# Queries and near keys as plain fp32 products, class-ordered mixtures, and a last attention in two halves, in an eight-core encoder kernel

## The chip, the cores and the metric

The kernel runs on the 8 cores of one Trainium2 chip. Each core computes 64 of the 512 tokens from its own copy of all weights; the cores exchange nothing. The engines of a core are PE (TensorE, matrix products), DVE (VectorE), ACT (ScalarE), POOL (GpSimd, unused here) and SP (SyncE, whose queue issues all transfers). The metric is the time of one execution on the device in microseconds (us), of the slowest core.

## The reference

Two layers on x (512 tokens by 1024 features), each a token mixer and a feed-forward part, both behind a norm that a conditioning vector c modulates. Layer 0 mixes by attention in three dilated groups, layer 1 by a gated convolution.

```python
mod = (silu(c) @ ada_w[i] + ada_b[i])          # shift, scale, gate, twice
h = rms_norm(x, norm_mix_g[i]) * (1 + sc1) + sh1
# layer 0: for each group g of ((128, 1), (512, 4), (2048, 16)) = (window, dilation)
qkv = (h @ w_qkv).reshape(B, S, 3, 3, 16, 64)  # groups, q/k/v, heads, head dim
q, k = rope_partial(qkv[:, :, g, 0], pos), rope_partial(qkv[:, :, g, 1], pos)
o, lse = dilated_attention(q, k, qkv[:, :, g, 2], dil, window // (2 * dil))
# the three groups are weighted by softmax over their lse, then @ w_o
# layer 1: (b * conv3(c * u)) @ w_out, where b, c, u = h @ w_in
x = x + g1 * y
x = x + g2 * swiglu_ffn(rms_norm(x, norm_ffn_g[i]) * (1 + sc2) + sh2)
```

All is fp32. `w_qkv` is 1024 x 9216, the feed-forward parts 1024 x 5632 and 2816 x 1024, `ada_w` 1024 x 6144 in each layer.

## The kernel before

**Data.** A core holds all 512 tokens, turned so that its own stand in a window: 68 columns (`OWNED`) need queries, 196 (`W0`) are near keys of the group with dilation 1, all 512 are far keys of the two other groups. Weights come as 122 slabs of 1 MB (`load_slab`, L550): 36 for queries, keys and values, 4 for the attention's output (`WO`), 33 for each feed-forward part, 16 for the convolution. The conditioning weights come as 96 blocks of 512 KB (`load_chunk`, L556); DVE multiplies each with c and sums it (`chunk`, L844). 16 of these come first, the other 80 are spread over the attention stage.

**Split products.** A weight slab that meets many columns is split on the chip: ACT casts it to a high part in reduced-precision fp32 (`highs`, L600), DVE subtracts to get a low part over the raw slab (`lows`, L836), and PE adds three products, high by high, high by low, low by high (`three`, L1190 to L1192). Slabs V1 and V2 of the values are not split; they meet PE as plain fp32.

**Quarters, tiles and slots.** The 16 heads are worked in four quarters of four. A quarter is 11 tiles (`TILES`), one to a slot: Q1, Q2, Q0 (queries of groups 1, 2, 0, tokens by features), QT (their transposes, after ACT has copied them out, L700 and L1206), V0 (near values), and K1, K0, K2 in two parts each. All tiles alternate between PSUM banks 0 and 1, and a tile waits until the tile two before it has been read. DVE then rotates each key tile and the turned queries (`rotate`, L895 to L899); far keys are written ordered by class (token modulo 4).

**Attention of a quarter** runs in the slots of the next one (`attention_slots`, `AT`): scores of two heads (`scores`, L1132), mask, exponent and normalisation on DVE and ACT, four transposes of the probabilities a head (`transpose`, L1145; copied out at L643 and L644), then 16 mixing steps (`mix`, L1161): the probabilities meet the tokens `htok`, not values, and ACT copies each step from one of two banks into `mixed` (L656), there ordered by query. The values step (`values`, L1180 and L1184) multiplies `mixed` by slabs V1 and V2. The last quarter's attention has no next quarter to run under; it follows in slots 44 to 53, until the first output product.

**Order.** Each engine's program is one written list, slot by slot; nothing reorders it. Within a slot PE does the values step, transposes, scores, mixing, then the tile; ACT its casts first, then what attention needs; DVE its subtractions, blocks and normalisations, then the rotation. SP issues strictly in order: slab n waits until slab n - 6 (same buffer) is used; blocks are issued behind the slab three ahead of theirs, and each waits until the block before it in its ring of six is consumed. From `WO` on 11 slab buffers turn (`LATER_ORDER`), since those of h, of one split and of the conditioning ring come free.

**The start.** Transfers, the norm of all tokens, then per 128 features: ACT scales and shifts x in place (L616) and casts it to `h_hi` (L619), DVE subtracts `h_lo` (L874). PE turns the tokens into `htok` in slots 0 and 1 (`turn_tokens`, L1117).

## Time and profile before

Median of three runs: 656.08 us (655.69 to 657.14). The profiled execution took 654.46 us; its span from the first to the last instruction is 652.7 us on the slowest core, 640.7 to 652.7 over the eight.

| engine | busy us | share of the span |
|---|---|---|
| PE, products | 516.7 | 79% |
| PE, loads of the stationary operand | 429.5 | 66% |
| DVE | 449.6 | 69% |
| ACT | 278.2 | 43% |
| transfers, 183 MB | mean 280 GB/s | 83.1% of 16 engines |

Busy time is a mean over stages with different limits; a stage's bound is read from its own stretch. Times in rows count from the span's start. In a row of instructions stand the start, the duration, the engine and line, output <- inputs, how many were merged, and in brackets the idle time before and what ended it. Of a product's inputs the moving operand stands first and the stationary second; the shapes after them are rows by columns of the stationary one, then of the moving one. A duration holds the way through the array, so products that follow each other start closer than that. PEclk is the granted clock of TensorE as a share of 2.4 GHz.

### The profile page before, as it was taken

How to read it: one execution, taken by the hardware profiler on the slowest of the kernel's cores; microseconds unless marked ns; L12 is line 12 of the kernel's file. 1: busy time of each engine (PE TensorE's matmuls, PEld its weight loads, DVE VectorE, ACT ScalarE, POOL GpSimd, SP SyncE). 2: the span in 40 equal slices, each digit the busy share in tenths (PEclk: the TensorE clock that was granted, in tenths of full speed). 3: DMA queues.
4: the chain of work that ended last, by engine and by line, in shares of the span. 5: the costliest groups of instructions: out<-in, count | busy, mean ns of one | idle time of the engine just before them, and what ended most of it. 6: DMA issues, size and time to landing. Idle time of an engine off the chain costs nothing.

```text
span 652.7 us, 9972 instructions; the slowest of 8 cores (640.7 to 652.7 us)
## 1 busy us (share of the span) xinstructions
PE 516.7 (79%) x4120; PEld 429.5 (66%) x4120; DVE 449.6 (69%) x658; ACT 278.2 (43%) x393; POOL 0.2 (0%) x4
## 2 busy tenths in 40 slices
PE   3127788579796796967997779899999899699863
PEld 1017677577776786766886569899965898466410
DVE  0998899998676887679874426778888897422203
ACT  4177211443432434234340565777786672223301
POOL 0000000000000000000000000000000000000000
PEclk9757797789797798988999789899999899799998
DMA  8999999996419995199954926799999999999991
GB/s 250 337 325 332 332 338 305 301 299 211 149 65 292 339 332 199 66 276 334 342 210 160 319 119 248 254 315 338 345 336 341 341 329 345 344 342 342 321 369 70
DMA packets 33479, 182.97 MB, mean 280 GB/s; under 512 B 4184, under 2 KB 4440, under 8 KB 17818
## 3 DMA queue, kind: packets, MB, share of 16 engines
q1 hardware_dynamic: 33434, 182.33, 83.1%
q8 instruction: 33, 0.54, 0.3%
q14 instruction: 12, 0.10, 0.1%
HBM read 182.05 MB, written 0.26 MB: 279 GB/s over the span
## 4 chain that ended last, share of the span: by engine, by line
PE 48%; DMA 20%; DVE 18%; ACT 7%; issue 5%; SPq 1%; DVEq 0%; ACTq 0%
DMA ada_ring<-adaw 12%; PE ps L1190 11%; PE ps L1191 10%; PE ps L1192 10%; DMA w_raw<-wstream 8%; PE ps L1286 7%; DVE ada_ring L844 5%; PE ps L1161 4%; ACT w_hi L600 4%; DVE w_lo L836 3%; PE ps L1180 2%; DVE w_raw L844 1%; ACT mixed L656 1%; DVE w_lo_more L836 1%; PE ps L1145 1%
## 5 line engine op out<-in xcount | busy, mean ns | idle before, releaser
L844 DVE CUSTOM_DVE_ANT_0 ada_ring<-ada_ring,cond,ada_bias 128x1024 f32<-128x1024 f32 x88 | 110.7, 1282 | 30.0 <-DMA ada_ring<-adaw 29.3
L836 DVE TENSOR_TENSOR w_lo<-w_raw,w_hi 128x2048 fp32r<-128x2048 f32 x44 | 100.4, 2291 | 30.8 <-ACT w_hi L600 30.5
L600 ACT CAST w_hi<-w_raw 128x2048 fp32r<-128x2048 f32 x44 | 83.6, 1909 | 81.9 <-PE ps L1192 56.6
L1190 PE MATMUL ps<-h_hi,w_hi 128*128 128x512 f32 (+1 forms) x192 | 73.5, 383 | 8.6 <-DVE rope_b L896 8.6
L1191 PE MATMUL ps<-h_hi,w_lo 128*128 128x512 f32 (+1 forms) x192 | 71.5, 372 | 0.0
L1192 PE MATMUL ps<-h_lo,w_hi 128*128 128x512 f32 (+1 forms) x192 | 71.3, 371 | 0.0
L1190 PE MATMUL ps<-w_hi,h_hi 128*68 128x256 f32 (+1 forms) x160 | 51.5, 322 | 14.1 <-DVE w_lo L836 11.0
L1161 PE MATMUL ps<-probs_t,h_by_token 128*128 128x136 f32 x256 | 42.8, 316 | 19.7 <-ACT mixed L656 18.5
L656 ACT COPY mixed<-ps 128x272 f32<-128x272 f32 x64 | 38.0, 666 | 38.0 <-PE ps L1161 37.7
L1190 PE MATMUL ps<-w_hi,act_parts 128*66 128x256 f32 x184 | 52.6, 286 | 1.8 <-DVE act_parts L1007 1.8
L1161 PEld LDWEIGHTS ps<-probs_t,h_by_token 128*128 128x128 f32 x256 | 37.3, 211 | 24.8 <-ACT mixed L656 22.7
L1191 PE MATMUL ps<-w_hi,act_parts 128*66 128x256 f32 x184 | 52.1, 283 | 0.0
L1191 PE MATMUL ps<-w_hi,h_lo 128*68 128x256 f32 (+1 forms) x160 | 49.6, 310 | 0.0
L1190 PEld LDWEIGHTS ps<-h_hi,w_hi 128*128 128x128 f32 x192 | 40.0, 208 | 14.3 <-DVE rope_b L896 9.2
L1192 PE MATMUL ps<-w_lo,h_hi 128*68 128x256 f32 (+1 forms) x160 | 49.2, 308 | 0.0
L1192 PE MATMUL ps<-w_lo,act_parts 128*66 128x256 f32 x160 | 44.8, 280 | 0.0
L1191 PEld LDWEIGHTS ps<-h_hi,w_lo 128*128 128x128 f32 x192 | 40.1, 209 | 5.1
L1192 PEld LDWEIGHTS ps<-h_lo,w_hi 128*128 128x128 f32 x192 | 39.7, 207 | 5.4
L1192 PE MATMUL ps<-w_lo_more,act_parts 128*66 128x256 f32 x144 | 41.7, 290 | 0.0
L1190 PEld LDWEIGHTS ps<-w_hi,h_hi 128*68 128x68 f32 (+1 forms) x160 | 27.7, 173 | 16.6 <-DVE w_lo L836 11.4
L836 DVE TENSOR_TENSOR w_lo_more<-w_raw_more,w_hi 128x2048 fp32r<-128x2048 f32 x14 | 31.9, 2286 | 7.5 <-ACT w_hi L600 7.5
L1190 PE MATMUL ps<-w_hi_more,act_parts 128*66 128x256 f32 x120 | 34.6, 288 | 1.8 <-DVE act_parts L1007 1.8
(144 smaller groups left out, 946.8 us busy)
## 6 DMA issues: line engine op xcount, KB each, us to landing
w_raw<-wstream SPq DMA_DIRECT2D x77, 1024.0 KB, 12.1
w_raw_more<-wstream SPq DMA_DIRECT2D x45, 1024.0 KB, 13.7
ada_ring<-adaw SPq DMA_DIRECT2D x88, 512.0 KB, 11.4
w_raw<-adaw SPq DMA_DIRECT2D x8, 512.0 KB, 18.7
x_all<-xT SPq DMA_DIRECT2D x4, 512.0 KB, 8.5
cond<-cb SPq DMA_DIRECT2D x1, 512.0 KB, 3.4
x_own<-xown SPq DMA_DIRECT2D x1, 264.0 KB
cos<-rope SPq DMA_DIRECT2D x1, 256.0 KB
```

What stands on the lines that cost most here:

```text
L600: nc.scalar.copy(hi(n, ALL), raw(n, ALL)).then_inc(hi_ready, 1)
L656: nc.scalar.copy(dst, ps[:, YBANK + i % 2, 0:2 * n].rearrange("p (r m a) -> p r m a", r=2, a=NQ)).then_inc(y_ready, 1)
L836: nc.vector.tensor_tensor(lo(n, ALL), raw(n, ALL), hi(n, ALL).bitcast(F32), ALU.subtract).then_inc(lo_ready, 1)
L844: nc.vector.tensor_tensor_reduce(ada(c), ada(c), cond[:, :], 1.0, bias[:, m:m + 1], ALU.mult, ALU.add, modv[:, m:m + 1]).then_inc(mod_read ...
L1145: last = nc.tensor.transpose(ps[0:n, PTBANK, i * P:i * P + P], probs[:, b, col:col + n], idn[:, :])
L1161: last = nc.tensor.matmul(ps[:, YBANK + i % 2, a * n:a * n + n], htok[:, r, k * P:k * P + P], PT[:, r, :, :, :].rearrange("p g h n -> p (g ...
L1180: nc.tensor.matmul(outs[b], raw(n, w), mixed[:, k, (g - 1) * QHEADS + h, 0:T], start=(g == 1 and k == 0), stop=False)
L1190: nc.tensor.matmul(out_, a_hi, b_hi, start=first, stop=False)
L1191: nc.tensor.matmul(out_, a_lo, b_hi, start=False, stop=False)
L1192: return nc.tensor.matmul(out_, a_hi, b_lo, start=False, stop=stop)
L1286: last = nc.tensor.matmul(ps[half(k % 2), f % FILL_BANKS, col:col + QF], parts[:, k, 0:m], raw(n, w), start=(k < 2), stop=(k >= KT - 2))
```

## The change

- Query tiles become plain fp32 products of the raw slab by 68 columns of a new fp32 copy of the near tokens (`hwin`, tile `h_near`), features on the partitions, all three groups in one bank (7, shared with the output). QT and ACT's copies go; one rotation reads the bank. Near keys K0 also become plain fp32 products with `hwin`.
- Splits per quarter: V0, K1, K2 (three instead of seven), at slots written by hand (`SPLIT_AHEAD`).
- Far keys are stored in token order and the scores read them with a step of four; `mixed` is stored class by class and the values step reads it by query.
- At the start ACT writes `hwin` and `h_hi` directly; DVE makes the full x for the low part; the tokens are turned in slots 4 to 7.
- A quarter has 10 tiles. The last quarter's order is Q1, Q2, Q0, K1, K0, K2 first parts, then second parts, then V0; its first two heads' scores and transposes stand in slots 37 and 39, its mixing is two halves of 16 steps of half the columns, its values step is in slot 44. Earlier quarters' values step stands in slot 9 (8 for the third) of the next quarter.
- Blocks per slot are written by hand per quarter (16, 22, 22, 20 in sum), their ring has five buffers instead of six; slab 0 is issued four blocks earlier; buffers from `WO` on come in another order.
```diff
 RING, RING_MORE = 6, 5
-LATER_ORDER = (10, 0, 1, 6, 7, 8, 9, 2, 3, 4, 5)
+LATER_ORDER = (1, 2, 0, 10, 3, 6, 7, 8, 9, 4, 5)
 HI1, HI2 = 3, 2
-ARING = 6
+ARING = 5
 HEAD_SLOTS = (2, 3, 4, 5)
...
 
-QUARTER_SLABS = (("Q", 1), ("Q", 2), ("Q", 0), ("V", 0), ("K", 1), ("K", 0), ("K", 2))
+QUERIES = (("Q", 1), ("Q", 2), ("Q", 0))
 VALUE_SLABS = (("V", 1), ("V", 2))
-TILES = (("Q", 1, 0), ("Q", 2, 0), ("Q", 0, 0), ("QT", 0, 0), ("V", 0, 0),
-         *(("K", g, pair) for g in (1, 0, 2) for pair in (0, 1)))
+QUARTER_SLABS = (*QUERIES, ("V", 0), ("K", 1), ("K", 0), ("K", 2))
+QUARTER_SLABS_LAST = (*QUERIES, ("K", 1), ("K", 0), ("K", 2))
+TILES = (*(("Q", g, 0) for _, g in QUERIES), ("V", 0, 0), *(("K", g, part) for g in (1, 0, 2) for part in (0, 1)))
+TILES_LAST = (*(("Q", g, 0) for _, g in QUERIES), *(("K", g, part) for part in (0, 1) for g in (1, 0, 2)), ("V", 0, 0))
...
+        order += [(what, g, q) for what, g in (QUARTER_SLABS_LAST if last else QUARTER_SLABS)]
         if q:
             order += [(what, g, q - 1) for what, g in VALUE_SLABS]
-    return order + [(what, g, QUARTERS - 1) for what, g in VALUE_SLABS]
+        if last:
+            order += [(what, g, q) for what, g in (("V", 0), *VALUE_SLABS)]
+    return order
...
+SPLIT_SLABS = (("V", 0), ("K", 1), ("K", 2))
+SPLITS = [n for n in range(CONV_OUT) if n >= QKV_SLABS or STREAM[n][:2] in SPLIT_SLABS]
...
-SLOT_CHUNKS = (2, 2, 2, 1, 2, 2, 2, 2, 2, 2, 1)
+SLOT_CHUNKS = ((0, 0, 1, 1, 3, 3, 1, 2, 3, 2), *((1, 0, 1, 2, 3, 4, 1, 3, 3, 4),) * 2, (1, 0, 1, 3, 2, 4, 3, 2, 4, 0))
 CHUNKS = [divmod(c, KT) for c in range(JOBS * KT)]
...
+    at = {name: {} for name in "STYOX"}
+    for k in range(KT):
+        at["X"].setdefault(4 + k // 2, []).append(k)
...
+        base, first = (q + 1) * NT, 2 * KT * q
+        if q < QUARTERS - 2:
+            s, t, o, mixes = (0, 2), (2, 2, 4, 4), 9, ((5, 6), (6, 5), (7, 5))
+        elif q == QUARTERS - 2:
+            s, t, o, mixes = (0, 2), (2, 2, 4, 4), 8, ((5, 6), (6, 6), (7, 4))
+        else:
+            s, t, o, mixes = (-3, 0), (-1, -1, 2, 2), 4, ((0, 6), (1, 10), (2, 8), (3, 8))
+        for i, slot in enumerate(s):
             at["S"].setdefault(base + slot, []).append(2 * q + i)
-        for i, slot in enumerate((1, 2, 3, 4) if last else (1, 2, 4, 5)):
+        for i, slot in enumerate(t):
             at["T"].setdefault(base + slot, []).append(QHEADS * q + i)
...
+        for slot, n in mixes:
+            at["Y"].setdefault(base + slot, []).extend(range(first, first + n))
+            first += n
+        at["O"].setdefault(base + o, []).append(q)
...
+SPLIT_AHEAD = ((1, 3, 6),) * (QUARTERS - 1) + ((1, 3, 7),)
+HIGHS_AT = {NT * q + slot: [SPLITS[3 * q + i]] for q in range(QUARTERS) for i, slot in enumerate(SPLIT_AHEAD[q])}
+HIGHS_AT |= {QKV_TILES + slot: [WO + i] for i, slot in enumerate((1, 3, 4))}
...
             for c in range(HEAD_CHUNKS):
+                if c == SLAB_0_AFTER:
+                    load_slab(0)
                 load_chunk(c)
-            load_slab(0)
...
-                nc.scalar.activation(xall[:, k, :], xall[:, k, :], ACT.Identity, bias=modv[:, SH1 + k:SH1 + k + 1],
-                                     scale=aff[:, k:k + 1]).then_inc(hall_ready, 1)
-                act.wait_ge(hall_ready, k + 1)
-                nc.scalar.copy(hh[:, k, :], xall[:, k, :]).then_inc(hhi_ready, 1)
-            highs(1)
+                shift, scale = modv[:, SH1 + k:SH1 + k + 1], aff[:, k:k + 1]
+                nc.scalar.activation(hwin[:, k, :], xall[:, k, 0:W0], ACT.Identity, bias=shift,
+                                     scale=scale).then_inc(hwin_ready, 1)
+                nc.scalar.activation(hh[:, k, :], xall[:, k, :], ACT.Identity, bias=shift, scale=scale).then_inc(hhi_ready, 1)
...
+                xk = xall[:, k, :]
                 dve.wait_ge(hhi_ready, k + 1)
+                nc.vector.tensor_scalar(xk, xk, aff[:, k:k + 1], modv[:, SH1 + k:SH1 + k + 1], ALU.mult,
+                                        ALU.add).then_inc(hall_ready, 1)
+                dve.wait_ge(hall_ready, k + 1)
                 nc.vector.tensor_tensor(hl[:, k, :], xall[:, k, :], hh[:, k, :].bitcast(F32),
                                         ALU.subtract).then_inc(hlo_dve, 1)
...
-                    to, a3, b3 = queries[:, :, :], a2, b2
-                elif g:
-                    to = K[:, part, KCOL[g]:KCOL[g] + S].rearrange("p (r i) -> p r i", r=CLASSES)
-                    a3, b3 = by_class(a), by_class(b)
+                    to = queries[:, :, :].rearrange("p i n -> p (i n)")
                 else:
-                    to, a3, b3 = K[:, part, KCOL[g]:KCOL[g] + n], a, b
+                    to = K[:, part, KCOL[g]:KCOL[g] + n]
...
                     n = PER if g else W0
                     for r in range(CLASSES):
-                        key = KCOL[g] + (r * PER if g else 0)
+                        keys = slice(KCOL[g] + r, KCOL[g] + S, CLASSES) if g else slice(KCOL[g], KCOL[g] + W0)
                         for b in (0, 1):
                             last = nc.tensor.matmul(ps[r * ROWS:r * ROWS + NQ, SBANK + b, SCOL[g]:SCOL[g] + n],
                                                     queries[half(b), 2 * i + part, r:TQ:CLASSES],
-                                                    K[half(b), part, key:key + n], start=True, stop=True)
+                                                    K[half(b), part, keys], start=True, stop=True)
                 last.then_inc(s_done, 1)
...
+                                nc.tensor.matmul(ps[half(b), OBANK, pair * TQ:pair * TQ + TQ], raw(n, w),
+                                                 mixed[:, k, :, (g - 1) * QHEADS + h, :].rearrange("p r a -> p a r"),
+                                                 start=(g == 1 and k == 0), stop=False)
...
+                if (what, g) == QUERIES[0] and q:
+                    pe.wait_ge(qk_read, rotation[(q - 1) * NT + len(QUERIES) - 1])
+                    if q >= 2:
+                        pe.wait_ge(o_ready, 2 * (q - 1))
+                if what != "Q" and bank_read[j] is not None:
+                    pe.wait_ge(*bank_read[j])
...
-                    for k in range(KT):
-                        if j == 0:
-                            pe.wait_ge(hlo_dve, k + 1)
-                        w = slice(k * QF, k * QF + QF)
-                        last = three(ps[0:TQ, bank, 0:QF], hh[:, k, OWNED], hl[:, k, OWNED], hi(n, w), lo(n, w),
-                                     k == 0, k == KT - 1)
+                    for pair in (0, 1):
+                        i = 2 * GROUP_ORDER.index(g) + pair
+                        for k in range(KT):
+                            if j == 0:
+                                pe.wait_ge(hwin_ready, k + 1)
+                            w = slice(k * QF + pair * P, k * QF + pair * P + P)
+                            last = nc.tensor.matmul(ps[:, bank, i * TQ:i * TQ + TQ], raw(n, w), hwin[:, k, OWNED],
+                                                    start=(k == 0), stop=(k == KT - 1))
...
-                        t = slice(0, KLEN[g])
-                        last = three(ps[:, bank, t], hi(n, w), lo(n, w), hh[:, k, t], hl[:, k, t], k == 0, k == KT - 1)
+                        if g:
+                            last = three(ps[:, bank, :], hi(n, w), lo(n, w), hh[:, k, :], hl[:, k, :],
+                                         k == 0, k == KT - 1)
+                        else:
+                            last = nc.tensor.matmul(ps[:, bank, 0:W0], raw(n, w), hwin[:, k, :], start=(k == 0),
+                                                    stop=(k == KT - 1))
                 last.then_inc(tile_done, 1)
```

## Rows read from the trace of the kernel before

**Rows 1.** The page: GB/s in 40 equal slices; transfers issued (count, KB, us to landing).
```profile
GB/s 250 337 325 332 332 338 305 301 299 211 149 65 292 339 332 199 66 276 334 342 210 160 319 119 248 254 315 338 345 336 341 341 329 345 344 342 342 321 369 70
...
w_raw<-wstream SPq DMA_DIRECT2D x77, 1024.0 KB, 12.1
...
ada_ring<-adaw SPq DMA_DIRECT2D x88, 512.0 KB, 11.4
```

**Rows 2.** Busy time by stretch: us, busy PE, PEld, DVE, ACT, POOL, clock, transfers.
```profile
0.00:52.50 52.50, 13.16 (x32) 6.51 (x32) 36.22 (x56) 23.73 (x30) 0.20 (x4) 0.72 0.95 306
52.50:114.90 62.40, 53.05 (x286) 47.08 (x286) 56.00 (x78) 18.83 (x20) 0.00 (x0) 0.82 0.97 325
114.90:198.30 83.40, 65.12 (x597) 58.72 (x602) 67.93 (x110) 31.96 (x47) 0.00 (x0) 0.90 0.64 206
198.30:280.90 82.60, 66.92 (x596) 60.20 (x596) 63.16 (x107) 29.15 (x47) 0.00 (x0) 0.88 0.72 242
280.90:353.30 72.40, 61.87 (x593) 55.55 (x591) 58.08 (x104) 23.48 (x44) 0.00 (x0) 0.95 0.79 266
353.30:395.00 41.70, 28.58 (x346) 24.07 (x343) 12.68 (x32) 21.79 (x44) 0.00 (x0) 0.80 0.63 213
395.00:553.00 158.00, 152.94 (x1157) 138.09 (x1155) 130.20 (x131) 106.63 (x112) 0.00 (x0) 0.98 0.96 326
553.00:652.00 99.00, 75.03 (x536) 39.31 (x536) 25.31 (x49) 22.62 (x51) 0.00 (x0) 0.93 0.87 301
```

**Rows 3.** The chain of waits: start, us, what; its last wait.
```profile
609.57 31.48 DMA w_raw<-wstream
```

**Rows 4.** SP's queue in order of time: start, us for all, line, transfers issued.
```profile
243.59 11.03 SPq L556 DMA_DIRECT2D ada_ring<-adaw  x3
254.66 22.29 SPq L550 DMA_DIRECT2D w_raw<-wstream  x3
...
348.26 0.33 SPq L550 DMA_DIRECT2D w_raw_more<-wstream  x1
...
355.48 39.80 SPq L550 DMA_DIRECT2D w_raw<-wstream  x4
```

**Rows 5.** Groups by line and shape: busy us, mean ns of one, idle before.
```profile
L844 DVE CUSTOM_DVE_ANT_0 ada_ring<-ada_ring,cond,ada_bias 128x1024 f32<-128x1024 f32 x88 | 110.7, 1282 | 30.0 <-DMA ada_ring<-adaw 29.3
L836 DVE TENSOR_TENSOR w_lo<-w_raw,w_hi 128x2048 fp32r<-128x2048 f32 x44 | 100.4, 2291 | 30.8 <-ACT w_hi L600 30.5
...
L656 ACT COPY mixed<-ps 128x272 f32<-128x272 f32 x64 | 38.0, 666 | 38.0 <-PE ps L1161 37.7
...
L899 DVE TENSOR_TENSOR keys<-rope_a,rope_b 128x512 f32<-128x512 f32 x16 | 17.4, 1087 | 0.5
...
L898 DVE TENSOR_TENSOR rope_b<-rope_b,sin 128x512 f32<-128x512 f32 x16 | 11.1, 693 | 0.5
```

**Rows 6.** PE in order of time, merged: start, us, line, product, count, idle before.
```profile
65.84 0.57 PE L1206 MATMUL ps<-ident,queries_by_token 68*128 68x68 f32 x6 [0.55 <-ACT queries_by_token L700]
66.22 0.34 PE L1190 MATMUL ps<-w_hi,h_hi 128*98 128x256 f32 x1
...
71.77 0.28 PE L1192 MATMUL ps<-w_lo,h_hi 128*98 128x256 f32 x1
...
193.91 2.09 PE L1180 MATMUL ps<-mixed,w_raw 128*64 128x66 f32 x64
...
198.26 1.05 PE L1132 MATMUL ps<-keys,queries 64*17 64x128 f32 x48
...
239.96 0.48 PE L1190 MATMUL ps<-h_hi,w_hi 128*128 128x512 f32 x1
...
245.53 1.09 PE L1161 MATMUL ps<-probs_t,h_by_token 128*128 128x136 f32 x8
...
258.99 0.34 PE L1190 MATMUL ps<-h_hi,w_hi 128*128 128x196 f32 x1
...
261.74 1.11 PE L1161 MATMUL ps<-probs_t,h_by_token 128*128 128x136 f32 x8
```

319 lines of the change are left out of this document (143 added, 176 removed).

## The prediction

> **What bounds the kernel now.** I read the page first: its row of moved bytes by slice [rows 1]. After the first slice it is 299 to 338 GB/s up to the ninth, falls to between 65 and 211 in eight slices from the tenth to the twenty-fourth, and stays above 315 from the twenty-seventh on, bar the last. Almost every byte is loaded once, so each hole is time. Next the busy times by stage [rows 2], cut where the scores that open a quarter begin. The reader is to see three kinds of stage. Up to 114.9 us transfers run at 306 to 325 GB/s: the head and quarter 0. From 114.9 to 395 us nothing is full: quarters 1 to 3 take 83.4, 82.6 and 72.4 us with PE (TensorE) busy 62 to 67, DVE (VectorE) 58 to 68 and transfers at 206 to 266 GB/s, and the last quarter's attention then runs alone for 41.7 us, to 395. From 395 to 553 us PE is busy 153 of 158 us. At the end the chain of waits stands 31.48 us on weights [rows 3]. So the middle is bound by waits passed from engine to engine, and what follows starts when attention ends. The SP queue in order of time [rows 4] shows why the holes arise: three slabs took 22.29 us to issue from 254.66 on, because their buffers held slabs not yet used.
>
> **What the change does, by engine, for one quarter with another quarter's attention in it.**
>
> *Queries.* Now 3 tiles of 24 products; the split V tile has the same 256 moving columns and its 48 products start from 66.22 to 71.77 us [rows 6], 47 steps of 118 ns, so a query tile is 2.8 us. Six transposes follow, and ACT (ScalarE) copies between. After: 3 tiles of 16 fp32 products, 128 stationary by 68 moving columns. An fp32 product is two records: 32 products of the values step show as x64 [rows 6]. Nearest row: the six transposes of the queries, also 128 by 68, start at 65.84 and the next tile at 66.22, 63 ns each. So 32 x 63 ns = 2.0 us a tile. Upper bound: the mixing step, 128 by 136, eight records in 1.09 us, 136 ns each, 4.4 us a tile. I take 2.0, the row of the same shape: 6.1 us instead of 8.5 + 0.4.
> The Trainium skill (page "TensorE: Matmul & The Clock Gate", section "LDWEIGHTS (loading the stationary operand)") says that a load takes its columns over 1.2 GHz, an estimate of 107 ns here, which the 63 ns of the row do not bear out. By it the three tiles are 10.2 us; that is a rival below.
>
> *Near keys.* 24 split products take 2.75 us now (258.99 to 261.74). After: 16 records of 196 columns; at the mixing step's 136 ns per 136 columns that is 3.1 us, at the transposes' 63 ns per 68 columns 2.9. I take 3.0.
>
> *PE's sum.* 6.1 (queries) + 5.7 (V) + 4 x 5.57 (far keys, 239.96 to 245.53) + 6.0 (near keys) + 16 x 0.55 (mixing) + 4.35 (values, 193.91 to 198.26) + 2.1 (scores) + about 2.4 (transposes, left as they are) = 57.5 us [rows 6]. At the granted clock of 0.95 of the last quarter [rows 2] this is 60.5 us.
>
> *Reads that become strided.* Scores read keys every fourth column, and the values step reads the mixture class by class; no moving operand in the trace is read so. Bounds: nothing, or the ratio that DVE shows between the class-ordered key sum and a straight product of that size, 1087 to 693 ns [rows 5], 1.57 times: 0.57 x (2.1 + 4.35) = 3.7 us a quarter. I take nothing in the sum, as DVE is another engine, and keep 3.7 for the range; DVE itself gains 0.39 us on each of four key sums.
> The Trainium skill (page "SBUF — State Buffer", section "Door 1: The DMA port swizzle") says that each access which leaves a 16-byte line pays a penalty, and fp32 at a step of four does so at every element. The trace agrees on DVE by the 1.57 just read; for PE no run shows it, and the sum by that ratio would be 61.2 us.
>
> *VectorE.* Quarter 2 has it busy 63.2 us [rows 2]. Four of seven low-part subtractions go (4 x 2.29), the key sums give 1.6, two conditioning products of 1.28 come [rows 5] (22 instead of 20 a quarter, as quarter 0 gets 16): 55 us. *ScalarE* loses four casts and three query copies; the mixture copy, 666 ns into a strided target, becomes a straight one, between 0.33 (half) and 0.67 us; even 0.67 is beside the next tile. It was never busy over 32 us of a quarter.
>
> *Transfers.* Per quarter 9 slabs and 22 conditioning blocks of the sizes of [rows 1]: 9 x 1.049 + 22 x 0.524 = 21.0 MB, at 338 GB/s 62.0 us. They are now the longest sum, ahead of PE's 60.5. The stalls that go are PE's wait for query copies and ACT's casts standing ahead of mixture copies; late next is the third slab of a quarter's start, V0, issued only when the last key tile is done, and the blocks that DVE takes before each rotation. The busiest engine now lacks 10.5 us of the last quarter's length (72.4 - 61.9); I give half, 5. **A quarter: 67 us.**
>
> *Start.* Up to quarter 0's last block 30.8 MB are to land (12 MB of head: inputs, tables, 16 blocks; 10 slabs; 16 blocks). 16.1 have landed at 52.5 us; the other 14.7 at 325 GB/s [rows 2] take 45, so 98 us, and with the last product and rotation the quarter ends at 100 instead of 114.9. Beside it, hidden: eight scale-and-shift passes move to DVE (0.69 each by the straight row, 5.5 us) while slabs 2 to 4 land, and 32 transposes of tokens with 8 copies move from the front to slots 4 to 7, 1 us of PE each; uncovered they would cost 9 us once. Slab 0 issued four blocks earlier delays those blocks by 3 us, behind DVE's own work on earlier ones.
>
> *New waits.* A quarter's first query tile waits for the rotation of the last queries and for the low parts of the output two quarters back, as both use bank 7; behind it stands all of PE. The low parts come on DVE after slot 9's blocks, a microsecond before they are wanted; if they are late, PE waits what the block is late, and that is in the 5 us. The others (ACT on mixtures before overwriting probabilities, SP on output products) were there in another form.
>
> *The last attention.* Its first scores and two transposes move under the last key and V tiles. Left: scores 1, gate spreads 1, 32 half mixtures at half of 0.55, 9, two transposes 1.2 with 3 of cast and gate copies ahead of their evacuation on ACT, values 4.35, copies 1, handovers 1.5: 22 us instead of 41.
>
> *After it.* Buffers are ordered so that nine slabs can load before the last output product, as now nine do (issues from 348.26, [rows 4]). Their 28 us fit between the output slots' release, some 27 us before attention ends, and that end. So the stage from 395 on starts in the same state and keeps its length. Memory placement and the gates' new address cost nothing: they add no instruction.
>
> **The sum.** 100 + 3 x 67 + 22 = 323 us for the end of attention, instead of 395 [rows 2]. The shift is -72. The profiled run took 654.46 us for a span of 652.7; the 1.8 around it stay, and the median of the runs is 656.08, 1.6 above. From the median: **584 us**, own range 572 to 596 (quarters of 63 to 71).
>
> **Rivals.**
> *Covered transfers.* Nothing but bytes counts: quarters of 62, start 99, tail 18: 303, a shift of -92, 564. For it: slices at 332 to 345 GB/s wherever buffers are free. Against: slabs still wait for slots. Chance 0.15.
> *The pace stays.* Waits form anew, quarters keep 83.4, 82.6, 72.4, and only start and tail gain: 100 + 238 + 22 = 360, -35, 621. For it: quarter 3 lacked no byte rate in its first half and yet took 72. Against: the sums of PE, DVE and ACT all fall. 0.17.
> *The first weights come late.* With five instead of nine slabs loaded when attention ends, 4 x 3.1 us are missing: 596. For it: SP issues in order, behind blocks. 0.07.
> *Loads of stationary operands pace the queries.* At the 136 ns bound PE's quarter is 57.5 + 7.0 = 64.5, at 0.95 68, with 5 of waits 73, end of attention 341: 602. This is the rule of the Trainium skill's TensorE page at a row's price; at the page's own 107 ns it would be 593. 0.05.
> *Slower: the ring of five.* Blocks have five buffers instead of six, and SP, in order, holds slabs behind a block that waits for DVE; three blocks took 11.03 us to issue from 243.59 on [rows 4]. If each five blocks wait a whole landing (11.4 us, [rows 1]), a product 1.3 and a rotation 3, 22 of them take 69 us, and nine slabs in series 28: 97 a quarter, end of attention 413, +18, 674. It decides from quarters of 91 us on. Against: five blocks hold 7.8 us of transfers, more than the 5 that DVE spends between them. 0.04.
> *It does nothing*, because new waits eat exactly the gain: 656. 0.02.
>
> **How the numbers follow.** The forecast itself has 0.5. The range 563 to 622 takes in the covered transfers, the late weights, the query loads and the pace that stays; what is left out is about 0.1. Under 0.2% cannot be told from no change. Faster by more: 0.94; within: 0.02; slower: 0.04.
>
> **What would show it.** Bytes by slice without holes up to about 300 us; the second quarter's scores near 100 us and then every 67; records of a query tile 63 ns apart (136 would be the loads); scores of one pair still 1.05 us (1.65 would be the stride); the first output projection near 323 us and the conv and second feed-forward stages unchanged in length. Wrong would be: quarters over 75 us with idle transfers, or an attention end that moves while the end of the kernel does not.

## The result and the profile after

The changed kernel took 623.81 us (623.40 to 624.78, 4 runs) where the kernel before, on the same chip, took 656.08 (655.69 to 657.14, 3 of 4 runs): a ratio of 0.951, 95% interval 0.949 to 0.953. In some executions, of either kernel and of those below, two cores of a die or more are granted less clock (in the changed kernel a mean of about 0.88, where the others have 0.92 to 0.93) and end later, so times, ratios and lengths are taken from executions and cores without that, whose number stands beside them. The prediction of 584 was 40 us too low, and the time lies 2 us above its range. Of the shift of 72 us it named, 32 came.

The page of the changed kernel, its slowest core (5), with the bytes by slice that answer to [rows 1]; then two groups of its part 5, the queries and the copies of the mixtures (busy us, mean ns of one, idle before; 32 of the 80 copies are of half size):

```profile
span 622.4 us, 10184 instructions; the slowest of 8 cores (614.4 to 622.4 us)
...
PE 539.6 (87%) x4192; PEld 451.6 (73%) x4192; DVE 411.7 (66%) x650; ACT 233.8 (38%) x381; POOL 0.2 (0%) x4
...
GB/s 220 343 331 326 331 325 269 329 315 276 271 236 331 333 251 231 314 325 325 242 320 290 1 236 193 329 317 345 338 345 337 332 331 344 338 339 342 327 361 69
...
L1220 PE MATMUL ps<-h_near,w_raw 128*128 128x68 f32 x384 | 57.2, 318 | 21.2 <-DMA w_raw<-wstream 16.4
...
L682 ACT COPY mixed<-ps 128x272 f32<-128x272 f32 (+1 forms) x80 | 27.3, 341 | 63.2 <-PE ps L1170 61.5
```

Busy times by stage, as in [rows 2], cut where scores open a quarter (103.39, 171.71, 245.21, 320.54), at the first output product (359.70) and at the conv output:

```profile
52.50:103.39 50.89, 50.17 (x266) 45.68 (x265) 40.54 (x67) 11.66 (x13) 0.00 (x0) 0.86 0.99 313
103.39:171.71 68.32, 66.14 (x592) 58.84 (x592) 57.42 (x110) 17.66 (x40) 0.00 (x0) 1.00 0.92 295
171.71:245.21 73.50, 68.52 (x593) 60.45 (x592) 55.27 (x106) 17.76 (x40) 0.00 (x0) 0.95 0.87 287
245.21:320.54 75.33, 70.50 (x650) 61.63 (x649) 57.69 (x117) 19.85 (x47) 0.00 (x0) 0.95 0.89 294
320.54:359.70 39.16, 34.84 (x345) 32.90 (x344) 7.06 (x12) 16.25 (x45) 0.00 (x0) 0.78 0.47 168
359.70:522.68 162.98, 155.44 (x1168) 140.25 (x1166) 133.21 (x135) 109.14 (x117) 0.00 (x0) 0.97 0.93 316
522.68:622.40 99.72, 74.44 (x534) 38.81 (x534) 25.02 (x48) 22.59 (x51) 0.00 (x0) 0.94 0.88 299
```

In quarters 1 to 3 the holes are mostly gone: their transfers went from 206 to 266 GB/s to 287 to 295. One hole is deeper, under the last attention: a slice of 1 GB/s, and 168 GB/s over that stretch where [rows 2] has 213. And in quarter 1 PE is busy 66.14 of 68.32 us at the full granted clock, 1.00: its sum seems to pace, which the experiments test, and it is not the 57.5 us of the prediction. Against the forecast, quarter 0 ends 3.4 us late, the three quarters take 217 us instead of 201, the last attention 39.2 instead of 22, and what follows it some 4 us more than before: 41 us in this profile, 40 in the medians.

PE in order of time, with the records that answer to [rows 6] (start, us, line, product, count, idle before):

```profile
103.39 1.48 PE L1145 MATMUL ps<-keys,queries 64*17 64x128 f32 x48 [0.22 <-DVE keys L917]
104.79 7.36 PE L1220 MATMUL ps<-h_near,w_raw 128*128 128x68 f32 x64
...
115.33 3.79 PE L1220 MATMUL ps<-h_near,w_raw 128*128 128x68 f32 x32
...
157.82 4.00 PE L1186 MATMUL ps<-mixed,w_raw 128*64 128x68 f32 x64
...
335.86 0.63 PE L1158 MATMUL ps<-ident,probs 128*128 128x128 f32 x4 [3.25 <-ACT probs_t_near L665]
337.14 13.93 PE L1170 MATMUL ps<-probs_t,h_by_token 128*128 128x68 f32 x64 [0.66 <-ACT probs_t_near L665]
...
364.67 0.48 PE L1198 MATMUL ps<-w_hi,act_parts 128*66 128x256 f32 x1 [2.62 <-DVE act_parts L944]
```

Each line is one step of the prediction. A query tile is 32 records in 3.6 us, 112 ns apart, where 63 was taken. The values of a pair, read class by class, take 4.0 us where [rows 6] has 2.09 for straight ones. The scores of a pair last 1.48 us where they lasted 1.05. Sixteen half mixtures (64 records) stand for 13.93 us behind a wait of 3.25, and the granted clock there is 0.50, the lower of its two levels. And 5 us after the first output product PE waits 2.62 us for the low parts of the last output.

### The profile page after: what moved, and what is told of

Its sections match the earlier page's. It is cut to its first block, busy times and chain, and to the rows that moved or that the text cites. A ratio compares the mean times of both kernels' runs of the same rounds, so it can differ in the third digit from the quotient of the medians.

```text
span 622.4 us, 10184 instructions; the slowest of 8 cores (614.4 to 622.4 us)
## 1 busy us (share of the span) xinstructions
PE 539.6 (87%) x4192; PEld 451.6 (73%) x4192; DVE 411.7 (66%) x650; ACT 233.8 (38%) x381; POOL 0.2 (0%) x4
## 4 chain that ended last, share of the span: by engine, by line
PE 69%; DVE 12%; DMA 10%; ACT 5%; issue 2%; SPq 1%; DVEq 0%; ACTq 0%
PE ps L1198 12%; PE ps L1200 12%; PE ps L1199 12%; PE ps L1170 8%; PE ps L1295 8%; DMA ada_ring<-adaw 5%; PE ps L1186 5%; DMA w_raw<-wstream 5%; PE ps L1220 5%; PE ps L1238 3%; DVE ada_ring L859 2%; DVE w_lo L851 2%; ACT w_hi L621 2%; DVE w_raw L859 2%; PE ps L1158 1%
## 5 line engine op out<-in xcount | busy, mean ns | idle before, releaser
L851 DVE TENSOR_TENSOR w_lo<-w_raw,w_hi 128x2048 fp32r<-128x2048 f32 x30 | 68.6, 2290 | 44.5 <-ACT w_hi L621 44.3
L1220 PE MATMUL ps<-h_near,w_raw 128*128 128x68 f32 x384 | 57.2, 318 | 21.2 <-DMA w_raw<-wstream 16.4
L1220 PEld LDWEIGHTS ps<-h_near,w_raw 128*128 128x128 f32 x384 | 55.0, 231 | 25.7 <-issue 19.8
L1170 PE MATMUL ps<-probs_t,h_by_token 128*128 128x136 f32 (+1 forms) x320 | 50.4, 311 | 2.5 <-ACT probs_t_near L665 0.7
L1198 PE MATMUL ps<-h_hi,w_hi 128*128 128x512 f32 x128 | 51.5, 402 | 0.5 <-DVE rope_b L914 0.5
L1200 PE MATMUL ps<-h_lo,w_hi 128*128 128x512 f32 x128 | 50.0, 391 | 0.0
L1199 PE MATMUL ps<-h_hi,w_lo 128*128 128x512 f32 x128 | 49.8, 389 | 0.0
L1198 PE MATMUL ps<-w_hi_more,act_parts 128*66 128x256 f32 x120 | 34.5, 288 | 1.8 <-DVE act_parts L1019 1.8
L1199 PE MATMUL ps<-w_hi_more,act_parts 128*66 128x256 f32 x120 | 34.2, 285 | 0.0
L1186 PE MATMUL ps<-mixed,w_raw 128*64 128x68 f32 x512 | 32.0, 296 | 0.4 <-ACT mixed L682 0.4
L1186 PEld LDWEIGHTS ps<-mixed,w_raw 128*64 128x64 f32 x512 | 30.1, 156 | 1.5 <-issue 0.9
```

Source lines behind the costliest of these rows:

```text
L851: nc.vector.tensor_tensor(lo(n, ALL), raw(n, ALL), hi(n, ALL).bitcast(F32), ALU.subtract).then_inc(lo_ready, 1)
L1170: last = nc.tensor.matmul(ps[:, YBANK + i % 2, a * n:a * n + n], htok[:, r, k * P:k * P + P], PT[:, r, :, heads, :].rearrange("p g h n -> ...
L1186: nc.tensor.matmul(ps[half(b), OBANK, pair * TQ:pair * TQ + TQ], raw(n, w), mixed[:, k, :, (g - 1) * QHEADS + h, :].rearrange("p r a -> p ...
L1198: nc.tensor.matmul(out_, a_hi, b_hi, start=first, stop=False)
L1199: nc.tensor.matmul(out_, a_lo, b_hi, start=False, stop=False)
L1200: return nc.tensor.matmul(out_, a_hi, b_lo, start=False, stop=stop)
```

## The experiments

Theory A: PE's own sum paces, and three of its terms were mis-sized: queries by the load of their stationary operand, scores and values by the stride of the operand that streams in, half mixtures because a half step costs a whole one. Its rival: transfers and waits pace, and the longer records lie beside them.

Lengths in us, each read from the starts of the first products of a stage on one core; the ranges are over the cores so compared:

| kernel (cores) | quarter 1 | quarter 2 | quarter 3 | last scores to first output product | from there to the end |
|---|---|---|---|---|---|
| changed (8) | 68.3 | 70.3 to 73.5 | 71.3 to 77.1 | 39.2 to 39.6 | 260.8 to 264.4 |
| changed, again (8) | 68.2 to 68.4 | 68.8 to 74.0 | 71.3 to 75.2 | 39.2 to 39.6 | 259.7 to 262.1 |
| whole mixtures (4) | 68.3 to 68.4 | 70.5 to 72.2 | 71.4 to 74.9 | 28.3 to 29.1 | 260.0 to 262.7 |
| and straight values (8) | 66.1 | 67.6 to 71.3 | 71.2 to 74.4 | 26.5 to 27.5 | 260.6 to 263.3 |
| whole mixtures, runs of 17 (4) | 64.5 | 67.5 to 68.5 | 70.8 to 71.7 | 24.7 to 25.6 | 261.3 to 263.1 |
| keys by class (2) | 68.1 | 70.2 to 70.6 | 70.2 to 71.3 | 39.2 | 261.1 to 262.3 |
| later block (8) | 68.2 to 68.4 | 68.3 to 68.7 | 71.4 to 73.3 | 39.6 to 39.7 | 260.2 to 262.4 |
| two banks, late split (6) | 68.2 to 68.3 | 69.0 to 73.2 | 71.4 to 77.0 | 39.2 to 39.7 | 258.1 to 259.8 |
| joined (8) | 64.5 | 64.5 to 70.2 | 67.7 to 70.7 | 24.7 to 25.5 | 260.2 to 262.4 |
| joined, early cast (4) | 64.4 to 64.5 | 64.5 to 65.0 | 67.6 to 68.7 | 21.6 to 24.3 | 260.0 to 260.7 |

**The changed kernel again.** The other rows come from two chips, so the changed kernel ran again on one of them, that of the runs of 17, the later block, the two banks and the joined kernels.

> The changed kernel itself again, on the chip of these runs, as their measure: quarter 1 at 68.3 us on every core, quarters 2 and 3 between 70 and 75, the last attention 39.2, and 0.95 of the kernel before, by every theory.

It took 621.8 and 621.9 us (2 of 6 runs) beside a median of 650.3 of the kernel before (8 of 10 runs): 0.956. The quarters and the last attention are those of the first profile; the stage after it is 2 us shorter.

**What a query record costs.** Half of each query product is left out: one pair has half of the moving columns, the other half of the stationary ones.

```diff
-    w = slice(k * QF + pair * P, k * QF + pair * P + P)
-    last = nc.tensor.matmul(ps[:, bank, i * TQ:i * TQ + TQ], raw(n, w), hwin[:, k, OWNED], ...)
+    if pair == 0:   # 128 stationary, 34 moving columns
+        w, rows, cols, seen = slice(k * QF, k * QF + P), slice(0, P), TQ // 2, slice(64, 64 + TQ // 2)
+    else:           # 64 stationary, 68 moving columns
+        w, rows, cols, seen = slice(k * QF + P, k * QF + P + DH), slice(0, DH), TQ, OWNED
+    last = nc.tensor.matmul(ps[rows, bank, i * TQ:i * TQ + cols], raw(n, w), hwin[:, k, seen], ...)
```

> Half of the queries' work is left out, to price it: the first pair's products get 34 moving columns instead of 68 with the same 128 stationary columns, the second pair's keep 68 moving columns and get 64 stationary ones. Theory A (the load of 128 fp32 columns paces these products, at 112 ns a record): the first pair's 16 records stay at 105 to 112 ns, the second pair's fall to 55 to 65 ns; a tile takes 2.7 instead of 3.6 us, and the end comes 8 to 12 us earlier. Rival (the moving columns pace, for example because these fp32 reads cost more than the transposes' 63 ns for as many columns): the first pair falls to 55 to 65 ns and the second stays at 112. If neither pace is set by TensorE but by slabs and blocks, the tile shrinks and the end moves by less than 3 us.

PE's groups by shape on core 0, 105 to 112 us, two tiles of queries (busy us, mean ns of one):

```profile
L1224 PE MATMUL ps<-h_near,w_raw 128*128 128x34 f32 x32 | 3.9, 279 | 0.0
L1224 PE MATMUL ps<-h_near,w_raw 128*64 128x68 f32 x32 | 2.3, 226 | 0.0
```

The records overlap, so a row's busy time is 30 steps and two last records: (3.9 - 2 x 0.279) / 30 = 111 ns with 128 stationary columns and half the moving ones, (2.3 - 2 x 0.226) / 30 = 62 ns with 64 stationary and all the moving ones. Record by record the starts lie 111 to 112 and 59 to 60 ns apart; only the first step of each run of records is longer. Halving what streams in changes nothing; halving what is loaded halves the step. So with 128 stationary columns the load paces. With 64 it need not: near keys step 166 ns for 196 moving columns and whole mixtures 116 for 136, which carried on to 68 columns is an estimate of 59 ns for the stream alone. The Trainium skill (page "TensorE: Matmul & The Clock Gate", section "LDWEIGHTS (loading the stationary operand)") gives 107 and 53 ns for the two loads, an estimate by its rule. At the granted clock of 1.00 the trace agrees with the first within 5%, where the prediction had turned the rule down, and bounds the second at 59 to 60; at a clock of 0.50 the same records of 128 columns start 213 ns apart, and there the measurement decides. A tile takes 3.0 us, where 2.7 were expected. The end of this run (one execution, 637.3 us) can't be compared; on core 0 quarter 1 took 67.6 us, 0.7 less for the 1.8 that its tiles save, as PE then waited 0.9 for a normalisation.

**Whole mixtures.**

```diff
-    for heads in ((slice(0, 2), slice(2, 4)) if q == QUARTERS - 1 else (slice(0, 4),)):
+    for heads in (slice(0, 4),):
...
-    ..., ((0, 6), (1, 10), (2, 8), (3, 8))
+    ..., ((2, 8), (3, 8))
```

> The last quarter's mixtures in 16 whole steps behind its last transposes, as in the other quarters, in place of 32 half ones; nothing else is changed. Theory A (a product of 128 stationary columns costs its load, so a step over two heads costs what one over four does, about 1.08 us): 16 steps of 1.1 = 18 us of TensorE work go, and since TensorE's own sum sets the pace of the last quarter and of its attention, the end comes 8 us earlier (6 to 12); quarter 3 itself, which loses the first 16 half steps from its last two tiles, is shorter by most of it. Rival (the halves cost half, and their first 16 fill time in which TensorE would wait for queries or keys): the end comes 5 to 9 us later, as all mixtures now stand behind the last transposes.

609.3 to 612.6 us (3 of 6 runs), a ratio of 0.939 (0.934 to 0.944) to the kernel before, where the changed kernel has 0.951 and 0.956: 8 to 11 us of 650. All of it is in the last attention: 28.3 to 29.1 instead of 39.2. PE in order of time on core 4:

```profile
320.11 0.63 PE L1158 MATMUL ps<-ident,probs 128*128 128x128 f32 x4 [2.61 <-ACT probs_t_near L665]
321.40 11.14 PE L1170 MATMUL ps<-probs_t,h_by_token 128*128 128x136 f32 x64 [0.66 <-ACT probs_t_near L665]
```

The changed kernel has sixteen more half steps, ahead of its last transposes. On core 5 they stand in two pieces; the second fence has the stretch around them and that of the other sixteen (its last three numbers are clock, transfer share and GB/s):

```profile
321.94 3.28 PE L1170 MATMUL ps<-probs_t,h_by_token 128*128 128x68 f32 x24
326.81 5.36 PE L1170 MATMUL ps<-probs_t,h_by_token 128*128 128x68 f32 x40
```

```profile
320.54:332.00 11.46, 11.41 (x129) 10.21 (x129) 2.47 (x10) 5.98 (x20) 0.00 (x0) 1.00 1.00 328
337.14:351.07 13.93, 13.93 (x64) 13.73 (x64) 0.00 (x0) 4.10 (x15) 0.00 (x0) 0.50 0.12 51
```

The first sixteen took 8.3 us from start to start at a clock of 1.00, the other sixteen 13.93 at 0.50, behind the wait of 3.25. Sixteen whole steps take 11.14, at a mean clock of 0.85. So of the 11 us, 8.3 are the steps that go, the price of halving, and 2.8 are mostly clock. Record by record, half mixtures start 111 to 112 ns apart at the full clock and 213 at the lower one, as queries do; whole ones 115 to 116 and 227. One part of the expectation missed: quarter 3 was to be shorter, and kept its 71 to 75 us. The first sixteen half steps stood behind the last scores, with the rest, and not in quarter 3.

**Straight values.** With whole mixtures, and the mixtures stored by query:

```diff
-    mixed = sb("mixed", [P, KT, CLASSES, 2 * QHEADS, NQ])
+    mixed = sb("mixed", [P, KT, 2 * QHEADS, TQ])
...
-    mixed[:, k, :, (g - 1) * QHEADS + h, :].rearrange("p r a -> p a r"),
+    mixed[:, k, (g - 1) * QHEADS + h, :],
```

> As the run with whole mixtures, and the mixtures are also stored by query again, so that the values' products read 68 neighbouring words and the copies of the mixtures write with a stride, as in the kernel before. Theory A (a strided moving operand makes a product dearer: 64 records took 4.07 us where straight ones took 2.15): the values of a pair take 2.0 to 2.2 us instead of 4.07, 3.8 us a quarter; TensorE's sum paces, so the end comes another 10 us earlier than with whole mixtures alone (8 to 15). Rival (the pace is set by the transfers and by waits for blocks, and the values lie beside them): the records get shorter but the end stays within 3 us of that of the whole mixtures. Third reading (the length of the values' records came from somewhere else than the stride, for example from their stationary loads): the records stay at 4 us a pair.

A ratio of 0.932 (0.927 to 0.936; 3 of 4 runs), 606 us: 4 us below whole mixtures and not 10. Core 4: the values of a pair in order of time, and PE's two longest waits over quarter 1 (us in total, times, longest):

```profile
159.68 2.12 PE L1182 MATMUL ps<-mixed,w_raw 128*64 128x68 f32 x64
```

```profile
PE ps L1166 <- ACT mixed L678: 2.1, 6, 0.4
PE ps L1154 <- ACT probs_t_near L665: 1.6, 2, 0.8
```

The stride is the price: 2.12 us for the same 64 records. But the copies that now write with a stride take 657 ns, where straight ones of the same size take 387, PE waits for them 2.1 us a quarter, and of 3.8 us a quarter 2.2 arrive. A second pattern had the gain without that wait:

**Runs of 17.** Copies as in the changed kernel; the products read the mixture as it is stored, and put their output columns in order.

```diff
-    nc.tensor.matmul(ps[half(b), OBANK, pair * TQ:pair * TQ + TQ], raw(n, w),
-                     mixed[:, k, :, (g - 1) * QHEADS + h, :].rearrange("p r a -> p a r"), ...)
+    out_ = ps[half(b), OBANK, pair * TQ:pair * TQ + TQ]
+    nc.tensor.matmul(out_.rearrange("p (a r) -> p r a", r=CLASSES), raw(n, w),
+                     mixed[:, k, :, (g - 1) * QHEADS + h, :], ...)
```

> As the run with whole mixtures, mixtures stored by class with straight copies as in the changed kernel, but the values' products read them class by class, in runs of 17 neighbouring words, and the products' output columns are put back in order as they are written. Theory A (the products' length is the stride of the operand that streams in; the strided writes of the copies cost TensorE the 2.1 us of waits a quarter seen in the run with straight values): the values of a pair take 2.0 to 2.3 us, the waits for mixture copies are gone, quarter 1 falls from 68.3 to 64.3 us, and the end comes 2 to 4 us before that of straight values. Rival (a strided output costs as much as a strided input): the values of a pair stay at 4 us and the end at that of whole mixtures.

On core 4, the values of a pair and all of PE's waits in quarter 1:

```profile
156.01 2.11 PE L1187 MATMUL ps<-mixed,w_raw 128*64 128x68 f32 x64
```

```profile
PE ps L1158 <- ACT probs_t_near L665: 1.6, 2, 0.8
PE ps L1145 <- DVE keys L917: 0.2, 1, 0.2
```

The records take 2.11 us, the wait for copies is gone, and quarter 1 takes 64.5 us where the expectation had 64.3. What PE saves there (3.8) is what the quarter loses: quarter 1 is PE's sum. The four cores compared span 592.9 to 596.1 us; no execution is left for a ratio (the four took 613.6 to 627.3).

**Keys by class, and every second key.** The far keys are stored by class, so that scores read 128 neighbouring words; and, apart from that, scores that read every second word (half of the keys are not the ones asked for).

```diff
+    to = K[:, part, KCOL[g]:KCOL[g] + S].rearrange("p (r i) -> p r i", r=CLASSES)   # by class
...
-    keys = slice(KCOL[g] + r, KCOL[g] + S, CLASSES)
+    keys = slice(KCOL[g] + r * PER, KCOL[g] + r * PER + PER)                        # by class
...
+    keys = slice(KCOL[g] + r % 2, KCOL[g] + r % 2 + 2 * PER - 1, 2)                 # every second
```

> The far keys are stored by class by the last sum of the rotation (its reads and writes get the rearrangement), and the scores read 128 neighbouring words of them; everything else as in the changed kernel. Theory A (the stride of the moving operand is what took the scores of a pair from 0.99 to 1.40 us): scores 1.0 us again; the three sums of VectorE that write by class grow by no more than 0.5 us each. TensorE gains 0.4 us twice a quarter, 3 us in all; if VectorE's growth is beside other work the end comes 2 to 4 us earlier, if not it is within 2 us of the changed kernel. Rival (the scores' length comes from the queries, which were made feature-major and are also read with a step of four): scores stay at 1.3 to 1.4 us.

> The scores' products read every second word of the far keys instead of every fourth (other keys than the reference's, as many of them); all else is as in the changed kernel. Theory A with a line of 16 bytes (four neighbouring fp32 words come together, so the price goes by lines touched): the scores' far products cost half of the stride's surcharge, 1.10 to 1.25 us a pair beside 1.49 with step four and 1.06 with step one. Rival (any step other than one costs the same): 1.49 us again.

Far products of one pair by shape: the changed kernel (step four, core 5), by class (step one, core 7), every second (step two, core 1):

```profile
L1145 PE MATMUL ps<-keys,queries 64*17 64x128 f32 x32 | 1.1, 406 | 0.2 <-DVE keys L917 0.2
```

```profile
L1149 PE MATMUL ps<-keys,queries 64*17 64x128 f32 x32 | 0.7, 276 | 0.6 <-DVE keys L921 0.6
```

```profile
L1145 PE MATMUL ps<-keys,queries 64*17 64x128 f32 x32 | 0.7, 282 | 0.2 <-DVE keys L917 0.2
```

Both expectations for step two missed: it costs nothing on these records, neither half nor all of the surcharge. Two words apart is as good as neighbouring; four apart, one word in each 16 bytes, is 1.6 times as long. The Trainium skill (page "SBUF — State Buffer", section "Door 1: The DMA port swizzle") says that full bandwidth takes two accesses or more to a 16-byte line, and fp32 at a step of two just has two: the trace agrees in all three rows, now on PE. As for the time, the gain of keys by class is small: quarter 1 is 68.1 us, 0.2 less for the 0.8 that PE saves, as PE waits 0.4 more for VectorE's last sum, which now writes by class, and 0.4 for a normalisation. Its two cores compared spanned 614.1 us, its four executions took 638.4 to 641.4, none of which can be compared, and the one execution with step two took 643.9; so the expected 2 to 4 us at the end were not shown.

**The block of the first slot.** At the start of quarter 2 the chain of waits of the changed kernel (start, us, what; core 5) reads:

```profile
172.19 9.16 DMA ada_ring<-adaw
181.35 0.02 issue
181.37 1.28 DVE ada_ring L859
...
182.78 0.47 DVE probs L934
183.24 0.04 issue
183.29 1.13 PE ps L1158 x4
```

VectorE takes one conditioning block between the maximum and the normalisation of a quarter's first scores, and this block was issued at 172.19 us, behind slab V0, the last of three that waits for the last key tile:

```profile
159.56 12.58 SPq L570 DMA_DIRECT2D w_raw<-wstream  x3
172.19 0.43 SPq L576 DMA_DIRECT2D ada_ring<-adaw  x1
```

PE waits 2.8 us, and in the 6.7 us from 183.3 on its clock is 0.50. Take the block later:

```diff
-SLOT_CHUNKS = (..., *((1, 0, 1, 2, 3, 4, 1, 3, 3, 4),) * 2, (1, 0, 1, 3, 2, 4, 3, 2, 4, 0))
+SLOT_CHUNKS = (..., *((0, 0, 1, 3, 3, 4, 1, 3, 3, 4),) * 2, (0, 0, 1, 4, 2, 4, 3, 2, 4, 0))
```

> In the last three quarters the one conditioning block that VectorE takes in a quarter's first slot is taken two or three slots later instead; number and order of the blocks stay. Theory A (quarters 2 and 3 exceed quarter 1 because this block's transfer is issued only behind slab V0, so VectorE waits up to 5 us for it ahead of the scores' normalisation, and TensorE for that, after which its clock is low): quarters 2 and 3 come down from 70 to 75 us, different on every core, to 68 to 70 on all cores; quarter 1 stays at 68.3; the slowest core ends 6 us earlier (3 to 9). Rival (transfers bound these quarters, and the block is only where their lateness is first seen): the wait moves to a later block and rotation, and quarters 2 and 3 keep their lengths within 1 us.

Quarter 2 is 68.3 to 68.7 us on all cores instead of 68.8 to 74.0: there the block was the whole of it. All of PE's waits in that quarter, core 5:

```profile
PE ps L1158 <- ACT probs_t_near L665: 1.6, 2, 0.8
```

Quarter 3 came down less than expected, to 71.4 to 73.3; it has one more pair of scores and its transposes in PE (650 records instead of 593 in the changed kernel), and is at least 3 us longer than quarter 2. It took 617.9 and 618.5 us (2 of 5 runs), 3.6 below the changed kernel, a ratio of 0.948 (0.937 to 0.959), while 6 were expected.

**The hand-over to the output.** The output of the last quarter's pairs in two banks, for values, copies and low parts, and VectorE's split of the third output slab behind the last low parts.

```diff
+    bank = OBANK - (pair and q == QUARTERS - 1)
...
+LOWS_AT = {slot: n for slot, n in HIGHS_AT.items() if n != [WO + 2]}
...
-    for n in HIGHS_AT.get(j, ()):
+    for n in LOWS_AT.get(j, ()):
         lows(n)
```

> The changed kernel with two edits alone: the last quarter's values in two banks, and VectorE's split of the third output slab behind the low parts of the last output. Theory A (the 4 us that the stage after the attention lost are this hand-over: one bank for both pairs, and the low parts queued behind a split that waits for its cast): from the first output product to the end 258 to 259.5 us instead of 262.6; quarters and last attention as in the changed kernel; the end 3 to 4 us earlier. Rival (the stage lost its time to slabs that now come late): 262 to 263 us stay.

PE's waits from the first output product on, 351 to 380 us, core 1: the changed kernel, then this one.

```profile
PE ps L1198 <- DVE act_parts L944: 2.6, 1, 2.6
PE ps L1198 <- DVE act_parts L1019: 1.8, 1, 1.8
```

```profile
PE ps L1320 <- DVE x_normed L1008: 1.9, 1, 1.9
PE ps L1203 <- DVE act_parts L1022: 1.8, 1, 1.8
```

The wait of 2.6 us is gone, but 1.9 come back a little later, for the normalised rows: from the first output product to the end it is 258.1 to 259.8 us (median 259.3) instead of 259.7 to 262.1 (260.5). The wait is this hand-over's; it is worth 1.2 us between the medians, whose ranges just touch, and not 3 to 4. No execution is left for a time of its end (the six took 633.0 to 657.9). The kernel before had 256.5 to 260.4 over its cores (median 258.6). What was left of the 4 us of the first profile (262.7) was not there in the second profile of the same kernel, and stays open.

**Joined.** Whole mixtures, runs of 17, the later block and two banks; then also the late split, and ScalarE's cast of the first output slab one slot earlier, under the last V tile.

```diff
+HIGHS_AT[QKV_TILES - 1] = HIGHS_AT.pop(QKV_TILES + 1)
```

> Whole mixtures, values that read in runs of 17 with their output columns put back in order, the first slot's block moved two or three slots later, and the last quarter's values in two banks so that the first pair's output is copied and split while the second pair's products run. Theory A (TensorE's sum paces once the block's wait is gone): quarters of 64 to 66 us, from the last scores to the first output product 23 to 25 us, no wait of TensorE for the output's low parts; the end 28 us before the changed kernel's (22 to 33), a ratio to the kernel before of 0.90 to 0.92. Rival (transfers of 21 MB a quarter at the 338 GB/s of the start set at least 62 us a quarter and whatever TensorE saves turns into waits for slabs): quarters stay at 67 to 70 us and the end is within 5 us of the run with straight values, a ratio of 0.925 to 0.935.

> The run that joined whole mixtures, runs of 17, the later block and two banks, and two changes more in the last attention: the first output slab is cast by ScalarE one slot earlier, under the last V tile, where before it stood between the last softmax and the copies that the last transposes need; and VectorE splits the third output slab after the low parts of the last output, where before that split stood ahead of them and waited for its cast. Theory A (hand-overs between engines set the pace of this stretch, TensorE waits 2.6 us for the first copies and 2.45 us for the low parts, with a low clock after each): from the last scores to the first output product 22 to 23.5 us instead of 24.7, from there to the end 258 to 260 us instead of 262.0, the span of a core 581 to 585 us, a ratio to the kernel before of 0.90 to 0.91. Rival (the output's slabs, issued only when the last values are done, set the start of the output products): from the first output product to the end stays at 262.

The first took 594.8 us (1 of 4 runs), with quarters of 64.5, 64.5 to 70.2 and 67.7 to 70.7. PE then waited 2.4 us for the low parts as before, which was not expected: the two banks alone do not remove that wait. The second took 590.7 us (1 of 6 runs, so no interval; the five others 603.7 to 607.8), 0.908 of the 650.3 of the kernel before. It is the fastest here. Core 5, stages from quarter 1 on, and PE at the last transposes:

```profile
102.80:167.40 64.60, 62.35 (x595) 55.08 (x596) 56.88 (x105) 17.68 (x40) 0.00 (x0) 1.00 0.92 296
167.40:231.90 64.50, 62.30 (x595) 55.02 (x594) 55.03 (x107) 17.68 (x40) 0.00 (x0) 1.00 1.00 328
231.90:299.50 67.60, 64.81 (x653) 56.71 (x654) 58.30 (x123) 20.97 (x48) 0.00 (x0) 1.00 0.94 318
299.50:322.44 22.94, 19.84 (x281) 17.27 (x281) 7.17 (x14) 12.95 (x31) 0.00 (x0) 0.93 1.00 331
```

```profile
304.84 0.63 PE L1162 MATMUL ps<-ident,probs 128*128 128x128 f32 x4 [0.82 <-ACT probs_t_near L667]
306.14 11.40 PE L1174 MATMUL ps<-probs_t,h_by_token 128*128 128x136 f32 x64 [0.67 <-ACT probs_t_near L667]
```

The wait ahead of the last transposes fell from 2.6 to 0.82 us. The attention ends at 322.4; that the prediction had put 323 is a coincidence, as this is another kernel. From there to the end it stays at 260.0 to 260.7, where 258 to 260 were expected. PE is busy 62.3 of 64.5 us at a clock of 1.00, with the transfers at 296 to 328 GB/s: the rival, by which transfers hold the quarters at 67 to 70 us, did not come true in quarters 1 and 2. But in quarter 2 the transfers are busy all the time (share 1.00), so a still shorter sum of PE may find them in its way; no run shows that.

## Why the prediction was wrong, point by point

**What bounds the kernel, and that the rest starts when attention ends: right.** The holes of [rows 1] were waits and mostly went in the quarters; the middle shrank and the end moved with it. From the conv output on the length stayed (99.7 us; before 99.4, from 553.3 to 652.7). The rival of the pace that stays (621) came nearest in time, but not by its mechanism: quarters 1 and 2 did fall, by 15 and 9 us, and quarter 3 took 3 more.

**Queries, the step that failed first.** "I take 2.0, the row of the same shape": a tile takes 3.6. The row was six transposes, which step 63 ns; the records of a product with as many columns step by the load of 128 fp32 columns, 111 to 112 ns, with 34 or 68 moving ones. The mixing step was the nearer row, and itself misread: 136 ns is its duration by eight, which holds the way through the array once; from start to start it is 115 to 116. The rival of the loads, given 0.05, had this mechanism; its 602 us left the other terms as they were. In the sum 4.8 us a quarter are missing. They don't explain quarter 0's end, 3.4 us late: with the cheaper queries of the experiment it is at 101.6 to 104.0 us over the cores, beside 101.5 to 104.4 in the second profile, and on its core 0 PE waits 2.1 us there for a slab's low part. Transfers have a share of 0.99 in that quarter, at 313 GB/s instead of the 325 assumed, which is 2 us on the 14.7 MB; the rest stays open.

**Strided reads, the second.** "I take nothing in the sum": the values cost 3.8 us a quarter more, the scores 0.8. The bound kept for the range (1.57 times, 3.7 us) was of the right size, though the price is 1.9 times on the values and 1.6 on the far scores. The prediction's terms add up to 57.7, not 57.5. With the near keys 0.7 cheaper than forecast (2.65 us a tile), the sum is 57.7 + 4.8 + 4.6 - 0.7 = 66.4, and the row of quarter 1 has 66.14.

**Transfers as the longest sum, and 5 us of waits.** That followed from the too small sum of PE. At 66 us PE paces and quarter 1 has only 2.2 us of idle time, at a clock of 1.00 instead of 0.95. The wait that the prediction named, blocks behind slab V0, did come, in quarters 2 and 3 alone, and is 0 to 6 us by core: the mechanism was right, the size was spread wrongly. One term of quarter 3 was put at nothing: the scores and transposes moved into it from the last attention, which make it about 3 us longer than quarter 2 where neither has that wait.

**The last attention.** "32 half mixtures at half of 0.55, 9": they took 22.6 us, 13.6 of the 17 that are missing. A record of a half step costs what one of a whole step does (112 and 116 ns), so sixteen take 8.3 at the full clock and both halves would be 7.6 over the forecast; 5.6 more are the clock of 0.50 under the second sixteen, which the forecast did not have. 3.9 more are the strided values. The wait ahead of the last transposes, 3.25, was in the forecast, as 3 us of cast and gate copies; moving the cast, together with the late split, took 1 to 3 us from this stretch (24.7 to 25.5, then 21.6 to 24.3).

**The stage after it.** "Keeps its length": it lost 4 us in the first profile and 2 in the second. The new thing, overlooked, is that one bank now holds both pairs' output, so the copies of the first no longer run under the second's products, and VectorE's split of the third output slab stands ahead of the low parts; undoing both took the 2.6 us wait away, and 1.2 us of the stage.

The SP queue and the ring of five, on which two rivals stood, did not decide: no quarter came near 97 us. Of the 40 us that were missing, the last joined kernel has 31 back on the chip of both (621.8 to 590.7).

## What to carry to other kernels

Price a small product from a row of the same operation (a transpose is not a product) and by the starts of its records, not by a duration. Here the load of 128 stationary columns set the step of fp32 products below some 130 moving columns (an estimate from 112 ns, and 116 for 136): fewer moving columns were then free, and halving a step along them halved nothing. Look at the granted clock behind each wait of PE, as a wait can cost more in the products behind it than in itself. Before an operand is stored in another order, write down who reads it and at what step; fp32 at a step of four costs PE 1.6 to 1.9 times, and the order can often be restored where the product writes. When the engine that paces gets shorter, look one step ahead on the engines that hand over to it: here the straight values met a copy, the cheaper queries a normalisation, and the output's hand-over a split and then a norm.

## What the runs showed of the hardware

- Records of fp32 products with 128 stationary columns start 111 to 112 ns apart with 34 or 68 moving columns (queries and half mixtures alike), 115 to 116 with 136, 166 with 196, and 59 to 60 with 64 stationary and 68 moving ones, all at a granted clock of 1.00. At 0.50 it is 213 ns with 34 or 68 moving columns and 227 with 136. So the step reads as the longer of a load and a stream, and both follow the clock.
- In the changed kernel's last attention the granted clock fell to 0.50 at 336.8 us, behind PE's wait of 3.25 us, stayed there through 13.93 us of half mixtures without a gap, and rose at 353.7, in the values. With whole mixtures, behind a wait of 2.61, it was back at 1.00 while they ran (core 4: a mean of 0.85 over them). Why is open.
- The step of the moving operand is free at two words (far scores 0.7 us a pair, as at one) and costs at four (1.1 us); in runs of 17 words it is free too (2.11 us for 64 records).
- Output columns written four words apart cost nothing: 2.11 us against 2.12 for neighbouring ones. The Trainium skill (page "SBUF — State Buffer", section "Door 1: The DMA port swizzle") says that any pattern which isn't contiguous in PSUM slows matmuls significantly; for these writes the measurement differs, and it decides.
- ScalarE's copy of a whole mixture (128 by 272) costs 657 ns with a strided target and 387 ns with a straight one.
